# One expert's tokens and weights gathered and turned at a time, three more weight tiles kept on chip, and the merge, the router and the experts in one block

**Profile.** The page is one execution under the profiler, slowest core; times in us unless marked ns, Lnnn a source line. Parts: engine busy times, 40 slices in busy tenths (PEclk is TensorE's granted clock), DMA queues, the critical chain, the costliest instruction groups (busy, mean ns, idle before and its releaser), DMA issues. The chain is left out here.

```text
span 2143.7 us, 25348 instructions
## 1 busy us (share of the span) xinstructions
PE 1734.5 (81%) x11074; PEld 1029.8 (48%) x11074; DVE 401.5 (19%) x701; ACT 293.0 (14%) x480; POOL 19.0 (1%) x40
## 2 busy tenths in 40 slices
PE   6999998999999999988999796656655666566665
PEld 4857865888688648878786431111111111111111
DVE  1425422232100022355443210000000000000001
ACT  2231313241100011220230110000000000000001
POOL 0000000000000000000000000000000000000000
PEclk9999999999999999999999798788888878888877
DMA  9531371344554223402415599999999999999997
GB/s 318 214 118 46 113 275 40 120 158 153 208 164 148 81 89 129 147 2 51 156 71 236 200 426 430 428 429 428 428 429 428 429 428 429 429 428 429 428 429 334
DMA packets 120007, 558.66 MB, mean 261 GB/s; under 512 B 15544, under 2 KB 50429, under 8 KB 95229
## 3 DMA queue, kind: packets, MB, share of 16 engines
q1 hardware_dynamic: 117193, 547.97, 64.0%
q10 hardware_dynamic: 2740, 9.59, 1.2%
HBM read 556.49 MB, written 1.05 MB: 260 GB/s over the span
## 5 line engine op out<-in xcount | busy, mean ns | idle before, releaser
L3329 PE MATMUL ps<-ring,xn 128*32 128x512 f32 x2048 | 320.4, 757 | 213.2 <-DMA ring<-in_w_exp_up 111.6
L3329 PEld LDWEIGHTS ps<-ring,xn 128*32 128x32 f32 x2048 | 62.0, 124 | 458.1 <-DMA ring<-in_w_exp_up 181.1
L3349 PE MATMUL ps<-ring,hT 128*32 128x512 f32 x1024 | 170.9, 802 | 103.1 <-DMA ring<-in_w_exp_down 94.9
L360 PE MATMUL ps<-hT,ring 128*128 128x256 f32 x1072 | 239.2, 385 | 4.8 <-PEq L1063 2.8
L360 PEld LDWEIGHTS ps<-hT,ring 128*128 128x128 f32 x1072 | 206.4, 193 | 36.8 <-issue 5.1
L886 PE MATMUL ps<-hT,ring 128*128 128x256 f32 x768 | 179.0, 383 | 0.0
L2110 PE MATMUL ps<-hT,ring 128*128 128x256 f32 x704 | 155.2, 384 | 1.8 <-PEq L729 1.8
L886 PEld LDWEIGHTS ps<-hT,ring 128*128 128x128 f32 x768 | 141.2, 190 | 19.8 <-issue 1.7
L2110 PEld LDWEIGHTS ps<-hT,ring 128*128 128x128 f32 x704 | 135.8, 193 | 21.0 <-issue 2.1
L3349 PEld LDWEIGHTS ps<-ring,hT 128*32 128x32 f32 x1024 | 32.1, 129 | 223.1 <-DMA ring<-in_w_exp_down 159.5
L3427 DVE TENSOR_TENSOR hT<-hT,ps 128x512 f32<-128x512 f32 x16 | 11.0, 688 | 571.8 <-PE ps L3329 566.7
(11 more groups left out here) (541 smaller groups left out, 1421.3 us busy)
## 6 DMA issues: line engine op xcount, KB each, us to landing
ring<-in_w_exp_up SPq DMA_DIRECT2D x64, 2048.0 KB, 26.4
ring<-in_w_exp_gate SPq DMA_DIRECT2D x64, 2048.0 KB, 25.7
ring<-in_w_exp_down SPq DMA_DIRECT2D x64, 2048.0 KB, 26.0
ring<-in_w_in SPq DMA_DIRECT2D x28, 2048.0 KB, 7.9
ring<-in_w_ffn_in SPq DMA_DIRECT2D x11, 2048.0 KB, 8.8
ring<-in_w_in SPq DMA_DIRECT2D x6, 1536.0 KB, 6.7
ring<-in_w_ada SPq DMA_DIRECT2D x4, 2048.0 KB, 18.7
ring<-in_w_out SPq DMA_DIRECT2D x4, 2048.0 KB, 13.7
```

What stands on the lines that cost most here:

```text
L360: last = nc.tensor.matmul(k.ps[:, 2 * slot + n // 2, (n % 2) * S:(n % 2 + 1) * S], wt[:, c, n * P:(n + 1) * P], src[:, c, 0:S], start=c == ...
L3329: last = nc.tensor.matmul(k.ps[32 * j:32 * j + 32, bank, :], xe[:, 2 * n + cc, :], slot(q, EFF)[:, cc, j * TILE:(j + 1) * TILE], start=n = ...
L3349: last = nc.tensor.matmul(k.ps[32 * i:32 * i + 32, Y + h, :], act_t[:, i, j, :], slot(q, D)[:, i, h * BANK:(h + 1) * BANK], start=j == 0, ...
```

**Old kernel.**

| | before |
|---|---|
| median of 3 runs, us | 2147.92 |
| lowest and highest, us | 2146.86, 2149.06 |
| the profiled execution's own time, us | 2145.48 |
| its span in the trace, us | 2143.7 |
| PE busy, us (share) | 1734.5 (81%) |
| DVE, ACT, POOL busy, us | 401.5, 293.0, 19.0 |
| DMA, MB moved | 558.66 |

**Computes.**

```python
def expert_choice_ffn(h, w_router, w_gate, w_up, w_down):
    b, s, d = h.shape
    cap = EC_CAPACITY * s // N_EXPERTS          # 32 tokens for each of 16 experts
    affinity = jax.nn.softmax((h @ w_router).astype(jnp.float32), axis=-1)
    top_val, top_idx = lax.top_k(affinity.transpose(0, 2, 1), cap)
    xe = jax.vmap(lambda hb, ib: hb[ib])(h, top_idx)
    act = jax.nn.silu(jnp.einsum('becd,edf->becf', xe, w_gate)) * jnp.einsum('becd,edf->becf', xe, w_up)
    ye = jnp.einsum('becf,efd->becd', act, w_down) * top_val[..., None].astype(h.dtype)
    return jax.vmap(lambda yb, ib: jnp.zeros((s, d), yb.dtype).at[ib.reshape(-1)].add(yb.reshape(-1, d)))(ye, top_idx)

# end of third_block
        merged = (jax.nn.sigmoid(gate_na) * (y_na @ w_branch_na[l])
                  + jax.nn.sigmoid(gate_rw) * (y_rw @ w_branch_rw[l])
                  + jax.nn.sigmoid(gate_mem) * (y_mem @ w_branch_mem[l]))
        x = x + merged @ w_out[l]
        x = x + expert_choice_ffn(rms_norm_3(x, norm_ffn_g[l]), w_router[l], w_exp_gate[l], w_exp_up[l], w_exp_down[l])
    return rms_norm_3(x, norm_final_g)
```

**Modification.**

- The merge, the router and the experts become one block.
- Rows are turned as they are, before their norm. The norm's gain goes into the router's weights, and the row's 1/rms is applied to the logits when their maximum is taken off. Each row tile's transposes and logits start by halves.
- Three more tiles of expert 0 (q = 6, 7, 8) are loaded beside the ring, over constants and activations that are no longer read; the ring's refills begin with tile 9 of expert 0.
- Expert 0's tokens are gathered two chunks at a time, the next pair between its tiles. Every expert gathers the tokens of the next one between its own gate and up tiles, and turns its own weights for the way back after its gate and up products. GpSimd copies the one-hot columns and the weights four times for that.
- The tables that spread the weights (four_times) go; the tables are ordered so that the lasting ones stand first.

```diff
-        "slot_number": np.broadcast_to(np.arange(CAP)[None, :], (P, CAP)),
+        "slot_number": np.broadcast_to(np.arange(1, CAP + 1)[None, :], (P, CAP)),
...
-    for n in range(4):
-        tables[f"four_times{n}"] = p == CAP * n + f % CAP
     w = p % GRID
     start = np.clip(w - NA_COLS // 2, 0, GRID - NA_COLS)
     c = np.arange(GRID)[None, :]
     tables["mirrored_window"] = np.where((c >= start) & (c < start + NA_COLS), 0.0, NEG)[::-1]
-    return {name: np.asarray(t, np.float32) for name, t in tables.items()}
+    lasting = ("ident", "four_idents", "eps", "slot_number")
+    order = (*lasting, *(name for name in tables if name not in lasting))
+    return {name: np.asarray(tables[name], np.float32) for name in order}
+LASTING_CONSTANTS = 2 * CAP + P + 1
...
-def third_merge(k, m, ahead):
...
+class Annex:
+    def __init__(self, k, tiles):
+        chan = k.chan[:, :, :].rearrange("p c s -> p (c s)")[:, 0:SLOT]
+        self.places = {6: k.constants[:, LASTING_CONSTANTS:LASTING_CONSTANTS + SLOT], 7: chan, 8: k.tok[:, 0:SLOT]}
+        self.landed = {q: k.sem(f"annex{q}_landed") for q in self.places}
+        self.done = k.sem("annex_done")
+        self.tiles = tiles
+    def load(self, sp, q):
+        sp.dma_start(self.places[q], self.tiles[q](0)).then_inc(self.landed[q], 16)
...
-def expert_choice(k, tiles, out):
+def third_merge_and_experts(k, m, ahead, tiles, annex, out):
...
-    xeT = tok[:, 0:4096].rearrange("p (c n) -> p c n", c=DC)
...
-    back = k.chan[:, :, :].rearrange("p c s -> p (c s)")[:, 0:EXP * S].rearrange("p (e s) -> p e s", e=EXP)
...
+    hot_next = xn[:, 1280:1280 + TT * CAP].rearrange("p (t n) -> p t n", t=TT)
+    copies = xn[:, 1344:1344 + TT * P].rearrange("p (t n) -> p t n", t=TT)
+    way = xn[:, 1600:1600 + S]
...
+    def ring_place(q, opening):
+        at = q if opening and q < RING else q - extra
+        return at % RING, at // RING
+    def tile_is_done(engine, e, q, opening=False):
+        if opening and q in annex.places:
+            engine.wait_ge(annex.done, sorted(annex.places).index(q) + 1)
+            return
+        u, turn_of_ring = ring_place(q, opening)
+        engine.wait_ge(k.tile_done[u], e * first + (base[u] + 2 + turn_of_ring))
...
+            issue(k, sp, m.loads[3:])
+            issue(k, sp, ahead[0:1])
+            annex.load(sp, 6)
+            issue(k, sp, ahead[1:4])
+            annex.load(sp, 7)
             sp.dma_start(gain, k.ins["norm_final_g_3"].partition_broadcast(P)).then_inc(k.loads, 16)
+            sp.wait_ge(m.merged, m.before["merged"] + DC // 2)
+            annex.load(sp, 8)
+            issue(k, sp, ahead[4:])
             with sp.Fori(0, EXP - 1) as e:
-                for q in range(RING, n_tiles + RING):
-                    u, turn_of_ring = q % RING, q // RING
-                    load(sp, e if q < n_tiles else e + 1, q % n_tiles, e * first + (base[u] + 1 + turn_of_ring))
-            for q in range(RING, n_tiles):
-                load(sp, EXP - 1, q, (EXP - 1) * first + base[q % RING] + 1 + q // RING)
+                for at in range(RING, n_tiles + RING):
+                    u, q = at % RING, at + extra
+                    load(sp, e if q < n_tiles else e + 1, q % n_tiles, u, e * first + (base[u] + 1 + at // RING))
+            for at in range(RING, n_tiles - extra):
+                u = at % RING
+                load(sp, EXP - 1, at + extra, u, (EXP - 1) * first + base[u] + 1 + at // RING)
...
+            def hot(e):
+                nc.gpsimd.tensor_copy(hot_next, one_hot[:, :, bass.ds(e * CAP, CAP)]).then_inc(hot_ready, 1)
+            def four_copies(e):
+                for t in range(TT):
+                    last = nc.gpsimd.tensor_copy(copies[:, t, :].rearrange("p (i n) -> p i n", i=4), over(weighted[:, t, bass.ds(e * CAP, CAP)], 4))
+                last.then_inc(copies_ready, 1)
+            pool.wait_ge(m.merged, m.before["merged"] + DC // 2)
             nc.gpsimd.memset(zeros, 0.0).then_inc(zeroed, 1)
-            pool.wait_ge(spread_even, 1)
-            nc.gpsimd.tensor_copy(way, back[:, 0, :]).then_inc(way_ready, 1)
-            pool.wait_ge(gathered_even, DC // 2)
-            pool.wait_ge(gathered_odd, DC // 2)
-            pool.wait_ge(spread_even, DC // 2)
-            pool.wait_ge(spread_odd, DC // 2)
-            u = last_up % RING
-            with pool.Fori(1, EXP) as e:
-                pool.wait_ge(k.tile_done[u], e * first + (base[u] + 1))
-                nc.gpsimd.tensor_copy(xe, xeT[:, :, bass.ds(e * CAP, CAP)]).then_inc(xe_ready, 1)
-                pool.wait_ge(way_used, e * (2 * TT))
-                nc.gpsimd.tensor_copy(way, back[:, bass.ds(e, 1), :].rearrange("p e s -> p (e s)")).then_inc(way_ready, 1)
+            pool.wait_ge(weights_ready, 1)
+            hot(1)
+            four_copies(0)
+            with pool.Fori(1, EXP - 1) as e:
+                pool.wait_ge(gathered, e + GATES)
+                hot(e + 1)
+                pool.wait_ge(way_turned, e)
+                four_copies(e)
+            pool.wait_ge(way_turned, EXP - 1)
+            four_copies(EXP - 1)
...
+            def gather(hot, chunks, bank=GATHERED):
+                for c in chunks:
+                    for t in range(TT):
+                        last = nc.tensor.matmul(k.ps[:, bank, c * CAP:(c + 1) * CAP], k.xs[:, t, c::DC], hot[:, t, 0:CAP], start=t == 0, stop=t == TT - 1)
+                return last
+            def turn_rows(t, h):
+                pe.wait_ge(m.added, m.before["added"] + 2 * t + h + 1)
+                for c in range(4):
+                    last = nc.tensor.transpose(k.ps[:, 4 + 2 * t + h, c * P:(c + 1) * P], k.x[:, t, h * BANK + c * P:h * BANK + (c + 1) * P], k.const("ident"))
+                last.then_inc(m.turned, 1)
+            def logits(t, h):
+                pe.wait_ge(m.hT_dve, m.before["hT_dve"] + 2 * t + h + 1)
+                if (t, h) == (0, 0):
+                    pe.wait_ge(k.vectors, ROUTER)
+                for c in range(4 * h, 4 * h + 4):
+                    last = nc.tensor.matmul(k.ps[:, LOGITS + t, 0:EXP], k.hT[:, c, t * P:(t + 1) * P], router[:, c, :], start=c == 0, stop=c == DC - 1)
+                if h:
+                    last.then_inc(k.products, 1)
+            def clear_sums(banks):
+                for b in banks:
+                    nc.tensor.matmul(k.ps[:, b, :], zeros[:, 0:P], zeros, start=True, stop=True, skip_group_check=True)
+            branch_products(k, pe, m)
             for c in range(DC):
+                for h in range(2):
+                    output_product(k, pe, m, 0, h, c)
+            for c in range(DC):
+                if c == 4:
+                    turn_rows(0, 0)
+                    turn_rows(0, 1)
+                output_product(k, pe, m, 1, 0, c)
+            for c in range(DC):
+                if c == 4:
+                    turn_rows(1, 0)
+                output_product(k, pe, m, 1, 1, c)
+            logits(0, 0)
+            logits(0, 1)
+            turn_rows(1, 1)
+            logits(1, 0)
+            logits(1, 1)
+            for t in range(TT):
+                pe.wait_ge(k.vectors, SHARED + t + 1)
+                last = nc.tensor.transpose(k.ps[0:EXP, AFFINITY, t * P:(t + 1) * P], aff[:, t, :], k.const("ident"))
+            last.then_inc(k.products, 1)
+            pe.wait_ge(zeroed, 1)
+            pe.wait_ge(m.stats_ready, m.before["stats_ready"] + TT)
+            clear_sums(range(3))
+            for at, src, ready in ((0, chosen, CHOSEN), (2 * EXP, number, NUMBERED)):
+                pe.wait_ge(k.vectors, ready)
                 for t in range(TT):
+                    last = nc.tensor.transpose(k.ps[:, PLACES, at + t * EXP:at + (t + 1) * EXP], src[:, t * P:(t + 1) * P], k.const("ident")[0:EXP, 0:EXP])
+            last.then_inc(k.products, 1)
+            pe.wait_ge(k.vectors, HOT)
+            gather(one_hot, (0, 1), GATHERED).then_inc(gathered, 1)
             for sem in (silu, hidden, turned, *y_copied):
...
+            def turn_way(e):
+                pe.wait_ge(copies_ready, e + 1)
                 for t in range(TT):
-                    last = nc.tensor.matmul(k.ps[:, (c + 1) % 4, :], k.xs[:, t, c::DC], one_hot[:, t, :], start=t == 0, stop=t == TT - 1)
-                last.then_inc(gathered, 1)
-            def turn_weights():
-                pe.wait_ge(weights_ready, 1)
-                pe.wait_ge(gathered_even, DC // 2)
-                pe.wait_ge(gathered_odd, DC // 2)
-                for g in range(4):
-                    for t in range(TT):
-                        last = nc.tensor.transpose(k.ps[:, g // 2, g % 2 * S + t * P:g % 2 * S + (t + 1) * P], weighted[:, t, g * P:(g + 1) * P], k.const("ident"))
-                last.then_inc(weights_turned, 1)
-            def spread_ways(n):
-                if n == 0:
-                    pe.wait_ge(weights_copied, 1)
-                if n >= 4:
-                    pe.wait_ge((spread_even, spread_odd)[n % 2], (n - 4) // 2 + 1)
```

(179 more changed lines are left out.)

136 lines of the change are left out of this document (36 added, 100 removed).

**Forecast.** The prediction took the kernel to be bound by the expert-weight stream from the first refill on. Three tiles fewer (14.7 us) plus an earlier refill (13 us), less 2 us for starving, gave 2147.9 - 25.9 = 2122 us, range 2114 to 2134.

**Outcome.** The kernel now needs 1.2% less time.

The median went from 2148.49 us (2146.86 to 2149.49, four runs; the table above has the first three of them) to 2120.55 us (2118.9 to 2125.68, four runs); the ratio is 0.9875, 95% interval 0.9856 to 0.9893. The profiled execution of the changed kernel took 2119.61 us and has a span of 2117.8 us.

What follows compares the result with a forecast made beforehand.

Steps and rivals of the forecast that it cites:

- The first refill comes 13 us sooner, 7 us by the router and 5.8 us by the gather.: Between last row addition and first ring refill: 20 us become 13, the gather's 7.8 become 2.0, first refill near 1204 us.
- Three tiles fewer are worth 14.7 us, and a starved stream costs 2 us.: Expert weight stream after the first refill: 186 tiles become 183 at 4.9 us each; 2 us taken off for starving.
- The terms add up.: At the kernel's end: 14.7 us from fewer tiles plus 13 us from an earlier first refill give 27.7 us, before 2 us off.
- or a little longer: In expert 0, while no ring slot comes free: PE's work takes about as long as six refills, some 29 us, or slightly longer.
- The rival on the other side: Inside every expert: gather, turning and handshakes make PE the pace, giving back 30 us, 2152 us; no separate chance given.

**Why the prediction was right, and where one of its terms was too large.**

**The main cause.** The expert weights stream from memory as 192 tiles of 2 MB through a ring of six slots, and the kernel ends 12.6 to 14.2 us after the last of them has landed. They move at 428 GB/s, 4.9 us each, with the DMA engines busy all the time (share 1.01 from 1300 to 2100 us, before and after). The change makes the kernel about 28 us faster (2148.5 to 2120.6 us; ratio 0.9875, 0.9856 to 0.9893) because it starts that stream 13.2 us sooner and leaves it three tiles less to carry. Counted from the issue of the merge's output weights, called the mark here, the last tile landed after 1002.6 and 1004.0 us in two traces of the kernel before, and after 978.9 us in the changed one.

Three parts make up these 24 to 25 us. With the three extra tiles alone taken back the last tile landed 11.4 us later from the mark, and the kernel took 2132.0 us. With expert 0's tokens moreover gathered all at once before its first tile, and not two chunks at a time, it landed another 4.8 us later (2136.7 us). What is left to the kernel before is 7.6 to 9.0 us (995.0 against 1002.6 and 1004.0 us). It belongs to the router in one block with raw rows turned: with both other parts taken back, 11.4 us passed from the last row addition to the first gather, where it was 19.4 us, and the first refill came 7.4 us sooner from the mark. No run took the router back alone. By the medians of that chip the last step is 14 us (2150.8 to 2136.7 us); the 5 to 7 us by which that exceeds the time from mark to landing lie elsewhere in the executions, and their cause is open.

**"The first refill comes 13 us sooner, 7 us by the router and 5.8 us by the gather."** Right. From the last row addition to the first gather 19.4 us became 11.8 us, the gather ahead of the first tile 7.8 us became 2.1 us, and from the mark to the first refill 88.6 us became 75.4 us.

**"Three tiles fewer are worth 14.7 us, and a starved stream costs 2 us."** The mechanism was right and the cost of the starved stream too small. While TensorE works on the three extra tiles no ring slot comes free. The six refills that are under way carry the stream for 29.5 us of transfer (1200.1 us to about 1231, the start included); tile 9, the next to free a slot, was released at 1233.73 us, 33.6 us after the first refill and so 4.1 us more than those 29.5 us. In 1230 to 1240 us the DMA share fell to 0.67. The stream from the first refill to the last landing took 903.4 us where 183 tiles at the pace of the kernel before (914.05 us for 186, 4.914 us each) take 899.3 us: 4.1 us lost, not 2. By the pace of its second trace (915.2 us) it is 3.0 us; the two windows of the hole lack 4.0 us of transfer. With the next expert's gather moved behind the down tiles, tile 9 was released 9.2 us sooner, counted from the mark, the hole vanished, and the last tile landed 2.3 us sooner. It did not get back all 4 us, because the gather, put behind the down tiles, held up the next slot there (0.8 us at 428 GB/s in that stretch), and about 1 us is not accounted for. That the loss is the hole is also seen in the run with expert 0's tokens gathered at once and the extra tiles kept: no hole, and the last landing 899.8 us after the first refill.

**"The terms add up."** This is the step that failed, if by little. The forecast added an earlier first refill and three tiles fewer, each at full price, and took off 2 us. The two aren't independent: with the extra tiles on chip, tile 9's release holds the stream too, and that hangs on all of TensorE's work up to it and not on when the first tile is done. With expert 0's tokens gathered at once and the extra tiles kept, the first refill came 6.1 us later from the mark, tile 9 was released at the same time from it, and the last landing came only 2.4 us later. Without the extra tiles the same step was worth 4.8 us. Seen from the other term: the extra tiles were worth 11.4 us beside the gather in pairs, and 13.7 us, near their full 14.7 us, without it. So of the 5.8 us that the forecast gave to the pairs, about 2 us arrived. This is the same loss of 4 us as that of the hole, and not one more. These shares come from single traces, and two traces of the kernel before differ by 1.4 us. From the mark to the last landing the change gave 13.2 + 10.6 = 23.8 us (25.1 us against the second trace of the kernel before) where the forecast had 25.9 us (its terms as it added them, 14.7 + 13 - 2, make 25.7 us). The medians differ by 27.9 us; executions also differ ahead of the merge, where the traces reached the mark anywhere from 1124.7 to 1131.7 us, and no run shows whether the change has a part in that. So the agreement of the total to 1.5 us is in part luck.

**Why the hole was mis-sized.** The forecast said that TensorE would take about as long as six refills, "or a little longer", and gave its items no price. The trace has them, for the 33.6 us from the first refill to the release of tile 9: 18.1 us for seven gate and up tiles (not eight: the first is done by then) and three pair gathers, 7.8 us for the gather of expert 1, 1.9 us for clearing a bank of sums, which the forecast left out, 1.5 us for the turning, and 4.3 us for two down tiles. The gather of expert 1 is 32 products of 128 x 32 in 7.81 us, 0.244 us each. That is what the same products had cost in the kernel before (7.79 us), there at a granted clock of 0.50. At 1.00 they were not cheaper, and they did not slow down when the clock fell. Windows of the gather before, and of that in the changed kernel (length; busy PE, PEld, DVE, ACT, POOL; PEclk; DMA share; GB/s):

```profile
1204.80:1208.80 4.00, 3.95 (x17) 3.98 (x17) 0.00 (x0) 0.00 (x0) 0.53 (x1) 0.50 0.43 135
```

```profile
1220.00:1222.00 2.00, 2.00 (x10) 2.00 (x9) 0.00 (x0) 0.00 (x0) 0.00 (x0) 1.00 1.02 434
1224.00:1226.00 2.00, 2.00 (x10) 2.00 (x10) 0.00 (x0) 0.00 (x0) 0.00 (x0) 0.50 1.01 434
```

In all three the weight load (PEld) is busy without a pause. That points to the weight load as what paces them. Minimum, median and maximum ns of one load: of the gather in the kernel before, of the gather in the changed kernel, and of its router's logits:

```profile
L3272 PEld LDWEIGHTS ps<-tok,xs x32: 312/335/336, 1204.8 to 1212.2; 128*128 128x128 f32 x32
```

```profile
L3220 PEld LDWEIGHTS ps<-xn,xs x136: 312/335/336, 1218.2 to 1412.2; 128*128 128x128 f32 x136
```

```profile
L3234 PEld LDWEIGHTS ps<-narrow_w,hT x32: 186/192/192, 1180.8 to 1185.1; 128*128 128x128 f32 x32
```

The gather loads every eighth float of a row (`k.xs[:, t, c::DC]`), the logits load adjacent ones: 335 against 192 ns for the same 128 x 128. The Trainium skill, "SBUF — State Buffer", in the section on the DMA port swizzle, says that SBUF has "16-byte cachelines" and that each access which crosses to a new line pays; four floats lie in one. The trace agrees in direction, with 335 against 192 ns. No run here changed the stride alone.

**The rival on the other side**, that the gather and turning inside every expert would make TensorE the pace and bring 2152 us, fell. TensorE was busy 581 instead of 493 of 800 us, and the stream's share stayed 1.01. Done twice in 14 experts (678 of 800 us), that gather left the time from the mark to the last landing at 978.9 us, and the time in relation to the kernel before where it was (0.9869 and 0.9875).

**What to carry to other kernels.**

Where a stream of weights sets the end, price a change by two questions alone: when can the stream first run, and how many bytes does it still have to carry; compute added between transfers is free as long as slots come free in time. But tiles parked outside the ring open a stretch in which no slot is returned, so sum the compute up to the first ring tile behind them and hold it against the transfers under way (here 33.6 against 29.5 us). Where the compute is longer, it sets the stream's real start, and moving work around within that stretch gives little: 6 us of an earlier first refill were worth 2.4 us here. When single terms of a few us are at stake, measure from a mark in the trace just ahead of the change, since here the executions differed by up to 7 us before reaching it.

**What the runs showed of the hardware that was not expected.**

The granted clock of TensorE fell during the gather and moved with it. In the changed kernel the clock is 1.00 from 1210 to 1220 us, the gather starts at 1218.25 us, and the clock is 0.67 in 1220 to 1230 us, and 0.50 in 1224 to 1226 us, with the gather still running. With the gather moved to 1227.94 us it stayed 1.00 through the down tiles, and was 0.50 in the second half of the gather and behind it. Windows of that run:

```profile
1222.00:1227.90 5.90, 5.90 (x56) 1.56 (x48) 0.00 (x0) 0.59 (x1) 0.00 (x0) 1.00 1.01 430
1227.90:1231.00 3.10, 3.10 (x17) 3.06 (x13) 0.69 (x1) 0.00 (x0) 0.00 (x0) 0.94 1.00 428
1231.00:1235.50 4.50, 4.50 (x20) 4.50 (x20) 0.00 (x0) 0.00 (x0) 0.00 (x0) 0.50 1.00 424
```

0.50 is 1.2 GHz, 1.00 is 2.4 GHz. TensorE was busy without a pause in all three windows; what changed is what it ran, small products (32 columns each) at one for 0.244 us. No run changed their size or pace alone. Behind the gather in the changed kernel the two clearing products took 2.05 us, with it moved away 1.13 us. So the gather cost its own 7.8 us and 1.4 us more in what followed: tile 9 was released 9.2 us sooner without it. The gather itself was no slower at 0.50 than at 1.00: 10 products in 2 us at either.
